# Last head of a memory attention: the order of the out-weight splits on VectorE and ScalarE

### What does this kernel compute?

```python
def memory_cross_attention(h, m, w_q, w_kv, w_o):
    q = (h @ w_q).reshape(B, S, MEM_HEADS, MEM_HEAD_DIM).astype(F32)
    kv = (m @ w_kv).reshape(B, M, 2, MEM_HEADS, MEM_HEAD_DIM).astype(F32)
    s = jnp.einsum('bqhd,bkhd->bhqk', q, kv[:, :, 0]) * (MEM_HEAD_DIM ** -0.5)
    p = jax.nn.softmax(s, axis=-1)
    o = jnp.einsum('bhqk,bkhd->bqhd', p, kv[:, :, 1]).reshape(B, S, MEM_HEADS * MEM_HEAD_DIM)
    return o.astype(h.dtype) @ w_o
```

### Which lines change?

The low splits of blocks 0 and 1 go from before the softmax of the last head to behind the split of its probabilities. That of block 2 goes behind the copy of the first half of the output, ahead of the first tile's split (`low_mo(0)`), that of block 3 behind `low_mo(0)`. On ScalarE the high splits of blocks 4 and 5 go behind the first copy and `high_mo(0)`, those of 6 and 7 behind the second copy.

```diff
 def last_head(h):                       # ScalarE
     ...
-    for n in (S_MO + 4, S_MO + 5):
-        high_s(n)
     for t in range(2):
         act.wait_ge(m_o, 4 * h + 2 * t + 1)
         sc.activation(mem_o[:, 2 * h, half(t)], ps[:, 2 * t, :], ACT.Copy).then_inc(m_o_act, 1)
         if t == 0:
             high_mo(0)
-        high_s(S_MO + 6 + t)
+        for n in (S_MO + 4 + 2 * t, S_MO + 5 + 2 * t):
+            high_s(n)
 ...
 def attend_mem(h):                      # VectorE
-    if h == MEM_H - 1:
-        for n in (S_MO, S_MO + 1):
-            low_s(n)
     for j in range(0, NT + 2, 2):
         ...
     if h == MEM_H - 1:
         for t in range(2):
             low_pt(h, t)
-        for n in (S_MO + 2, S_MO + 3):
+        for n in (S_MO, S_MO + 1):
             low_s(n)
     for t in range(2):
         ...
         ve.tensor_copy(mem_o[:, 2 * h + 1, half(t)], ps[:, 2 * t + 1, :]).then_inc(m_o_dve, 1)
         if h == MEM_H - 1:
             if t == 0:
+                low_s(S_MO + 2)
                 low_mo(0)
-            for n in (S_MO + 4 + 2 * t, S_MO + 5 + 2 * t):
+            for n in ((S_MO + 3, S_MO + 4, S_MO + 5), (S_MO + 6, S_MO + 7))[t]:
                 low_s(n)
```

### Where does the old version spend its time?

The page is one execution under the profiler, slowest core; times in us unless marked ns, Lnnn a source line. Parts: engine busy times, 40 slices in busy tenths (PEclk is TensorE's granted clock), DMA queues, the critical chain, the costliest instruction groups (busy, mean ns, idle before and its releaser), DMA issues. The chain is left out here.

```text
span 2195.9 us, 27800 instructions
## 1 busy us (share of the span) xinstructions
PE 2133.6 (97%) x10672; PEld 1765.5 (80%) x10672; DVE 1181.5 (54%) x1353; ACT 880.8 (40%) x1390; POOL 788.0 (36%) x639
## 2 busy tenths in 40 slices
PE   7999999999999999999999999999999999999997
PEld 7888888888877777778777788878888888888885
DVE  7644444358684355553345555354854444446777
ACT  6433333335443544442322344243633333335444
POOL 1764646474461000000231100001184656547365
PEclk9999999999999999999999999999999999999999
DMA  4332323376453011112231252042142333339644
GB/s 144 103 127 96 132 99 115 126 282 216 142 174 103 17 27 31 31 28 70 66 96 59 74 181 62 20 146 84 39 153 96 127 103 115 115 117 334 182 130 173
DMA packets 138309, 249.06 MB, mean 113 GB/s; under 512 B 11393, under 2 KB 76946, under 8 KB 132546
## 3 DMA queue, kind: packets, MB, share of 16 engines
q1 hardware_dynamic: 138178, 247.29, 34.7%
HBM read 182.18 MB, written 62.98 MB: 112 GB/s over the span
## 5 line engine op out<-in xcount | busy, mean ns | idle before, releaser
L1720 PE MATMUL ps<-xc,wg 128*128 128x512 f32 x1176 | 457.6, 389 | 2.7 <-issue 2.7
L1721 PE MATMUL ps<-xc,wg 128*128 128x512 f32 x1176 | 457.5, 389 | 0.0
L1722 PE MATMUL ps<-xc,wg 128*128 128x512 f32 x1176 | 457.5, 389 | 0.0
L2370 DVE TENSOR_TENSOR d_op<-d_raw,d_op 128x1024 fp32r<-128x1024 f32 (+1 forms) x154 | 219.9, 1459 | 114.1 <-ACT d_op L1199 113.4
L1720 PEld LDWEIGHTS ps<-xc,wg 128*128 128x128 f32 x1176 | 220.8, 188 | 49.3 <-issue 3.5
L1722 PEld LDWEIGHTS ps<-xc,wg 128*128 128x128 f32 x1176 | 220.8, 188 | 45.7
L1721 PEld LDWEIGHTS ps<-xc,wg 128*128 128x128 f32 x1176 | 220.8, 188 | 45.7
L1731 PE MATMUL ps<-d_op 128*128 128x512 f32 x616 | 240.2, 390 | 0.5 <-DVE d_op L2370 0.5
L1732 PE MATMUL ps<-d_op 128*128 128x512 f32 x616 | 239.7, 389 | 0.0
L1733 PE MATMUL ps<-d_op 128*128 128x512 f32 x616 | 239.7, 389 | 0.0
L1199 ACT ACTIVATE d_op<-d_raw 128x1024 fp32r<-128x1024 f32 (+1 forms) x154 | 140.4, 936 | 188.8 <-DMA d_raw<-in_w_ff_down 66.8
(11 more groups left out here) (341 smaller groups left out, 4172.1 us busy)
## 6 DMA issues: line engine op xcount, KB each, us to landing
w_raw<-in_w_ff_gate SPq DMA_DIRECT2D x22, 1024.0 KB, 6.6
w_raw<-in_w_ff_up SPq DMA_DIRECT2D x22, 1024.0 KB, 5.4
hid_dram<-hid SPq DMA_DIRECT2D x22, 1024.0 KB, 4.6
sums_dram<-h_sums SPq DMA_DIRECT2D x22, 1024.0 KB, 3.9
d_raw<-in_w_ff_down SPq DMA_DIRECT2D x88, 256.0 KB, 5.1
d_raw<-sums_dram SPq DMA_DIRECT2D x88, 256.0 KB, 3.5
d_raw<-hid_dram SPq DMA_DIRECT2D x66, 256.0 KB, 5.1
raw<-in_w_mix_in SPq DMA_DIRECT2D x24, 512.0 KB, 4.0
```

What stands on the lines that cost most here:

```text
L1720: mm(acc, hi, x_hi, start=STARTS[q] and k == 0, stop=False, skip_group_check=True)
L1721: mm(acc, hi, x_lo, start=False, stop=False, skip_group_check=True)
L1722: last = mm(acc, lo, x_hi, start=False, stop=k == 3, skip_group_check=True)
L2370: op = ve.tensor_tensor(lo, src, f32(hi), ALU.subtract)
```

### How long did it take before?

| what | value |
|---|---|
| median of 3 runs | 2197.77 us (2194.29 to 2197.95) |
| the profiled execution | 2197.62 us |
| its span in the profile | 2195.9 us |
| TensorE matmul busy | 2133.6 us (97%) |
| VectorE busy | 1181.5 us (54%) |
| ScalarE busy | 880.8 us (40%) |
| TensorE's waits from 1400 to 1560 us | 3.4 us for scaled probabilities, 0.4 us for the split of `mem_o` |

### Faster or slower?

New time over old: 1.0020, so close to no change.

The change makes the kernel slightly slower: 2201.47 us against 2196.34 us, the medians of ten runs each; the ratio is 1.0020 with a 95% interval of 1.0012 to 1.0028, that is 2.6 to 6.1 us; the two medians alone lie 5.1 us apart, 0.23%. The profiled execution of the changed kernel took 2202.09 us, with a span of 2200.4 us.

What follows compares the result with a forecast made beforehand. TensorE, busy 97% of the span, was taken to bound the kernel. The 2197.77 us of before plus 2.3 us, for the last weight row reaching TensorE late, gave 2200.1 us, range 2196.8 to 2203.5.

Steps and rivals of the forecast that it cites:

- the likeliest case: Whole kernel: time within 0.2% of before, chance 0.76; faster by over 0.2% had 0.04, slower by over 0.2% had 0.20.
- The main cause: Last memory head: low splits moved behind the softmax release raw buffers later, so TensorE gets row 7 1.1 to 3.4 us later.
- The softmax moves forward by 1.2 us, not by the 2.35 us of the two splits.: Last head: the second maximum needs scores TensorE ends about 1435.1, so softmax and tile 0's split gain only 1.2 us.
- The last load is issued some 3.3 us later and lands in 4.0 to 6.2 us; TensorE gets block 7 1.1 to 3.4 us later.: Last out weights: row 3's low split ends at 1452.1, the load lands 1456.1 to 1458.4, TensorE gets row 7 1458.4 to 1460.7.
- The forecast's way to the other side: Last head: full clock through the values, list another 0.9 us forward, loads landing in 4.0 us; no later row 7, about 2197.0 us.
- the sum's last one, that the loss ends with the late block: First out tile: TensorE starts 1.2 us earlier but waits for row 7; nothing behind gives that back; 2.3 us loss in all.
- How long the load takes was a range: Last out-weight load: about 6.2 us before, median of the four late loads 4.0 us, so landing at 1456.1 to 1458.4.

Runs made afterwards that it cites:

- Early buffers for all four blocks: Raw buffers of their own for blocks 4 to 7, in the changed kernel; 2195.67 us, ratio to before 1.0000 (0.9991 to 1.0009).

### Why was the prediction right, and where its sum fell short?

The forecast was a small loss, 2.3 us, with a range of 2196.8 to 2203.5 us and a loss or gain within 0.2% as the likeliest case. The kernel took 2201.47 us; the measured loss is 0.20% (0.12% to 0.28%), 2.6 to 6.1 us, on the very edge of that case (the medians alone give 0.23%). The direction, the cause and the range held, the size was put too low. Below, times are counted from the last low split of the queries on VectorE, just ahead of the last head's softmax, which the change doesn't touch; the first out tile is the first 128 rows of the out projection.

- *The main cause.* The forecast said that the splits moved behind the softmax delay the release of the raw buffers, and with it the load of the last block of out weights (block 7), which waits for the low split of block 3. That is what happens. In the changed kernel the load is issued 2.5 us later (18.2 instead of 15.8 us), ScalarE waits 2.79 us for it, and TensorE then 2.88 us. With a raw buffer of its own for block 7, whose load then goes ahead of those of blocks 4 to 6, and all lists as in the change, the changed kernel took 2194.86 us, 0.9998 of before (0.9989 to 1.0007): the loss is gone. With the old lists and only that load, with those behind it on the queue, held back until 20.1 us, the kernel took 2204.52 us, 1.0044 of before (1.0031 to 1.0058). The load is enough to make the loss, and taking it away is enough to undo it. The strongest other explanation, that the new order of the splits does the harm by itself, fell with the first of these runs.

- *The softmax moves forward by 1.2 us, not by the 2.35 us of the two splits.* Right: 1.3 us, because the second maximum waits for scores (0.75 us). What came of it was more than forecast: TensorE started the first out tile 2.15 us earlier, since the stretch at half clock in between was shorter. The last transposes took 1.09 us instead of 1.97, and the products of the values started every 0.43 us only until 13.1 us instead of 15.2 us. None of it reached the end.

- *The last load is issued some 3.3 us later and lands in 4.0 to 6.2 us; TensorE gets block 7 1.1 to 3.4 us later.* The forecast's own rows give 3.5 us from release to release (1452.1 less 1448.6 us), but the rest of its sum goes by the 1452.1 and stands. The issue was 2.5 us later, the load took 5.7 us, and block 7 came 1.8 us later: inside the bounds. The forecast's way to the other side was that the shorter pause keeps the clock up, brings the list forward by another 0.9 us and the load lands in 4.0 us, so that nothing is lost. Its first half came in size (2.15 us are 1.2 and another 0.95); the landing in 4.0 us didn't. In the profile of the changed kernel with idle products in the pause the load did land in 4.0 us, and block 7 was ready at 24.5 us, when TensorE took it before.

- *The step that failed is the sum's last one, that the loss ends with the late block.* The forecast added nothing behind it, though the trace of before already showed such a cost: a granted clock of 0.50 from 1444 to 1448 us, behind waits of 1.87 and 1.51 us. In the changed kernel's profile TensorE pauses 2.88 us, and the granted clock from 1458 to 1464 us is 0.72 instead of 1.00: a product every 0.43 us, the lower of the two levels (1.2 and 2.4 GHz), instead of every 0.23 us. From block 7 to the end of the tile it takes 8.07 us instead of 6.45, another 1.6 us. With the late block's 1.8 us that makes the 3.4 us by which the first tile is late. With the old lists and the load held back until 20.1 us, 8.07 us followed again, behind a pause of 3.73 us; behind pauses of 1.2 and 1.6 us in two other kernels it stayed at 6.5 us. That the pause brings the half clock fits all of these profiles, one of each kernel, but no run varied the pause alone. With twelve idle products put into the pause the clock stayed at 1.00 and the time was 1.0008 of before (0.9999 to 1.0017); but there the load landed in 4.0 us, and by its own lines the pause would have been about 1 us without them, so it doesn't show what the products did to the clock. The Trainium skill, page "TensorE: Matmul & The Clock Gate", section "HAM oscillation — how this bites in real kernels", describes this pattern: products throttled to half rate behind a wait for a DMA. The trace agrees with it behind the pauses of 2.88 and 3.73 us.

- *How long the load takes was a range, and rightly so.* The same load of 512 KB took 6.3 us in the profile of before, 5.7 in the change, and 4.0, 4.0, 4.3 and 4.2 us in four other runs that waited for it. With the old lists and the load held back until 18.3 us, it landed in 4.0 us and cost nothing that can be measured (1.0006, 0.9997 to 1.0016). So for a landing of 4.0 us the old order can take the load some 2.5 us later (18.3 less 15.8) with no loss in the time, though TensorE then stood still 1.2 us for block 7. The change, which issues at 18.2 us, uses that up; what a landing takes beyond 4.0 us is then paid. The Trainium skill, page "DMA: Bandwidth & Descriptors", section "Issuing engines are not separate DMA queues", says that transfers started by ScalarE, SyncE or GpSimd run on the same 16 DMA engines and interleave. In the change two gains of 512 KB and two feed-forward weights of 1 MB each are issued right behind this load (from 1451.1 to 1452.5 us); that they stretch it was not tried, and they follow as closely where it landed in 4.0 us.

What stays open: why the landing differs between runs with the same transfers around it (5.7 us in the change, 4.0 us with idle products in the pause, both with block 6's load issued 2.4 us ahead); and the rest of the loss of the kernel with the load held longest, 8.4 us by the medians. Its profile, of the fastest execution (mean granted clock 0.995), shows 3.9 us; the four slower executions ran at 0.988 to 0.990. Early buffers for all four blocks end the first tile 1.6 us sooner than before, in one profile, in which the values ran at full clock throughout; in the time (1.0000, 0.9991 to 1.0009) nothing of that can be seen.

### What carries over to other kernels?

Before a step is moved behind another one, look at what its end releases, and follow that to the last consumer: here a split frees a raw buffer, the buffer a load, the load two splits, and only then TensorE. Take such a chain's slack from the trace (here ScalarE already waited 2.32 us for the last load before the change) and move only what stays inside it, or cut the chain with one more buffer. Where the engine that bounds the kernel comes to a pause of some microseconds, add to the pause what its clock may cost behind it (in this out projection 1.6 us behind pauses of 2.9 and 3.7 us, nothing behind pauses of 1.2 and 1.6 us).

### What did the runs show of the hardware beyond that?

The granted clock in the stretch ahead differs between executions of the same instructions: with the old lists, products of the last head's values started every 0.43 us until 1448 us in the profile of before (granted clock 0.50 from 1444 to 1448 us), until about 1442 with the load held back, and not at all with the load held longest (1.00 from 1441 to 1448 us). From the table of stretches of before, and of the kernel with the load held longest:

```profile
1444.00:1448.00 4.00, 4.00 (x12) 3.14 (x11) 2.98 (x4) 3.47 (x5) 0.00 (x0) 0.50 0.00 0
```

```profile
1441.00:1444.00 3.00, 3.00 (x15) 2.45 (x14) 2.83 (x4) 3.00 (x5) 0.00 (x0) 1.00 0.00 0
1444.00:1448.00 4.00, 2.57 (x12) 1.84 (x11) 2.83 (x4) 1.93 (x3) 0.00 (x0) 1.00 0.43 131
```

TensorE had stood still twice ahead of them in each, for 3.4 us in all. The single times of one kernel spread over some 6 us (2193.53 to 2199.51 us for ten runs of before), more than the whole effect, and they go with the clock: of 35 executions of the kernel before in one session, those with a mean granted clock of 0.994 or more took 2191.2 to 2196.5 us, those with 0.991 or less 2198.4 to 2200.3 us. Only intervals over many runs and the stretch counted from a common event tell the effect of the change.
